# Chunked recurrence as products without the state, and a shorter weave of the first layer

### Which function is being tuned?

```python
def rwkv7_scan(r, decay, k, v, kk, a):
    def step(S, inp):
        r_t, w_t, k_t, v_t, kk_t, a_t = inp
        sa = jnp.einsum('bhvk,bhk->bhv', S, -kk_t)
        S = (S * w_t[:, :, None, :] + sa[..., None] * (kk_t * a_t)[:, :, None, :]
             + v_t[..., None] * k_t[:, :, None, :])
        return S, jnp.einsum('bhvk,bhk->bhv', S, r_t)
    ...

def rwkv7_group(p, ...):
    ...
    y = rwkv7_scan(r, decay, k, v, kk, a)
    mean = jnp.mean(y, axis=-1, keepdims=True)
    var = jnp.mean(jnp.square(y - mean), axis=-1, keepdims=True)
    y = (y - mean) * lax.rsqrt(var + RWKV_GN_EPS) * ln_w.reshape(H, N) + ln_b.reshape(H, N)
    y = y + jnp.sum(r * k * r_k, axis=-1, keepdims=True) * v
    return y.reshape(B, T, RWKV_WIDTH) * jax.nn.silu(gate)

def nsa_group(p, pos, ...):          # compressed, selected and window attention of four heads
    ...
    g = jax.nn.sigmoid(glog.reshape(B, T, Hn, N_BRANCH) + gate_b.reshape(Hn, N_BRANCH))
    o = g[..., 0:1] * o_c + g[..., 1:2] * o_s + g[..., 2:3] * o_w
    o = head_rms_norm(o, out_g.reshape(Hn, D))
    return o.reshape(B, T, NSA_WIDTH) * jax.nn.silu(gate)
```

### Which lines change?

`v` is transposed by a product with `ident - blk/64` instead of `ident`, which takes the mean over a head's 64 columns off it, so the mean product and the subtraction go. The columns `kx` of each chunk, transposed, and `u` (without the state) are joined in `KB`, and one set of products with the inverse (`ab`) makes `A` and `B` for all chunks. From these come `pt` (what takes a state to the next), `g` (what a state adds to the outputs) and then only three small state steps and two output steps. A part's rounds after the inverse go from 15 to 7. NSA's steps go from 11 rounds to 7, with the last two dense products placed behind the compressed scores. The gates and norm of NSA's first pair of heads (`nsa_out_*`) run beside the second pair instead of ahead of it.

```diff
 def inverse_tensor(K, M, pe, k, L):
+    for c in range(4):
+        done = tr(pe, M, b[:, c * 128:c * 128 + 128], L.KR(c, 0))
+    done.then_inc(*K.tell("pe", *k, "kx"))
...
+        if l == 1:
+            for c in range(4):
+                for h in range(2):
+                    at = c * 128 + h * 64
+                    done = mm(pe, b[:, at:at + 64], L.S4[c][h][:, 0:128], L.vt[:, at:at + 64], at == 0, True)
+            done.then_inc(*K.tell("pe", *k, "u"))
...
 def rwkv_tensor(K, M, pe, i, L):
+            if name == "vt":
+                done = mm(pe, b[:, cs], src[:, cs], sh.center, c == 0, True)
...
-    for c in range(4):
-        if c:
-            pe.wait_ge(*K.done("dve", *k, "M", c - 1))
-            mm(pe, b[:, 0:128], L.KR(c, 0), L.M[:, 0:128], True, False)
...
-        yield
-        pe.wait_ge(*K.done("act", *k, "u", c))
...
-        yield
-        pe.wait_ge(*K.done("act", *k, "xu", c))
...
-        yield
-    mm(pe, b, M.C("blk"), M.Y[i], True, True).then_inc(*K.tell("pe", *k, "mean"))
+    for z in range(2):
+        for j in range(4):
+            at = z * 512 + j * 128
+            done = mm(pe, b[:, j * 128:j * 128 + 128], L.XF[:, at:at + 128], L.KB[z][:, j * 128:j * 128 + 128],
+                      j == 0, True)
+        done.then_inc(*K.tell("pe", *k, "ab", z))
+    yield
+    state_tensor(K, pe, k, L, 0)
...
+    for c in (1, 2):
+        for h in range(2):
+            done = mm(pe, b[half(h), c * 64 - 64:c * 64], L.A(c, h), L.bt[:, c * 128 + h * 64:c * 128 + h * 64 + 64],
+                      c == 1, True)
+    done.then_inc(*K.tell("pe", *k, "pt"))
...
+    for c in (1, 2, 3):
+        for h in range(2):
+            done = mm(pe, b[half(h), c * 128 - 128:c * 128], L.A(c, h), L.S4[c][h][:, 384:512], c == 1, True)
+    done.then_inc(*K.tell("pe", *k, "g"))
+    yield
+    state_tensor(K, pe, k, L, 1)
+    outputs_tensor(K, pe, k, L, 0)
+    yield
+    state_tensor(K, pe, k, L, 2)
+    yield
+    outputs_tensor(K, pe, k, L, 1)
+    yield
+    mm(pe, b, M.C("blk"), L.tmp2, True, True).then_inc(*K.tell("pe", *k, "var"))
...
+def state_tensor(K, pe, k, L, c):
+    for h in range(2):
+        at = slice(c * 128 + h * 64, c * 128 + h * 64 + 64)
+        mm(pe, b[half(h), 0:64], L.kt[:, at], L.vt[:, at], True, False)
+        done = mm(pe, b[half(h), 0:64], L.bt[:, at], L.B(c, h), False, not c)
+    if c:
+        for h in range(2):
+            done = mm(pe, b[half(h), 0:64], L.PT[half(h), c * 64 - 64:c * 64], L.M[half(h), c * 64 - 64:c * 64],
+                      False, True)
...
+def outputs_tensor(K, pe, k, L, z):
+    for c in (2 * z, 2 * z + 1):
+        out = [b[half(h), c % 2 * 128:c % 2 * 128 + 128] for h in range(2)]
+        for h in range(2):
+            mm(pe, out[h], L.vt[:, c * 128 + h * 64:c * 128 + h * 64 + 64], L.S4[c][h][:, 128:256], c % 2 == 0, False)
+        for h in range(2):
+            done = mm(pe, out[h], L.B(c, h), L.S4[c][h][:, 384:512], False, not c)
+        if c:
+            for h in range(2):
+                done = mm(pe, out[h], L.M[half(h), c * 64 - 64:c * 64], L.KR(c, 1)[half(h), :], False, True)
...
 def nsa_tensor(K, M, pe):          # rounds of TensorE, in short
-    # kcv | q0, cmp | q1 | c2, ks | kw | vsw | turn vsw, gl | turn gl | cs | - | -
+    # kcv | q0, cmp | q1 | c2, gl | ks, turn gl, cs | kw | vsw (then turn vsw, in the heads' first round)
...
 def first_layer(rwkv, nsa, heads, out, memory, mem, then=(), norms=()):
     weave(*norms, chain(rwkv(0), rwkv(1)),
-          chain(both(chain(nsa(), heads(0), heads(1)), chain(memory(), mem(0), mem(1))), then, both(rwkv(2), rwkv(3))))
+          chain(both(chain(nsa(), heads(0), both(out(0), heads(1)), out(1)), chain(memory(), mem(0), mem(1))), then, both(rwkv(2), rwkv(3))))
```

More of the change, by code:

```diff
@@ L652, in lora_vector @@
     shifted_vector(K, M, v, ("wd",), 16, g.rt, g.wdad)
+    v.scalar_tensor_tensor(out=g.center, in0=M.C("blk"), scalar=-1.0 / 64, in1=M.C("ident"), op0=ALU.mult,
+                           op1=ALU.add).then_inc(*K.tell("dve", "center"))
     v.wait_ge(*K.done("act", "lam"))
@@ L711, in inverse_tensor @@
     done.then_inc(*K.tell("pe", *k, "ti"))
+    b = K.take(*k, "kx")
+    pe.wait_ge(*K.clear(*k, "kx"))
+    for c in range(4):
+        done = tr(pe, M, b[:, c * 128:c * 128 + 128], L.KR(c, 0))
+    done.then_inc(*K.tell("pe", *k, "kx"))
     yield
@@ L739, in inverse_tensor @@
         done.then_inc(*K.tell("pe", *k, "t", l))
+        if l == 1:
+            b = K.take(*k, "u")
+            pe.wait_ge(*K.clear(*k, "u"))
+            pe.wait_ge(*K.done("act", *k, "vt"))
+            for c in range(4):
[3 more added lines that the diff above has]
+            done.then_inc(*K.tell("pe", *k, "u"))
         if l < 5:
@@ L836, in inverse_scalar @@
     yield
+    columns_scalar(K, a, k, L, "kx")
     yield
@@ L843, in inverse_scalar @@
         yield
+        if l == 1:
+            columns_scalar(K, a, k, L, "u")
         if l < 5:
@@ L858, in inverse_scalar, with columns_scalar @@
     yield
+def columns_scalar(K, a, k, L, name):
+    a.wait_ge(*K.done("pe", *k, name))
+    for z in range(2):
+        to = L.KB[z].rearrange("p (j w q) -> p j w q", j=4, w=2)[:, :, 0 if name == "kx" else 1, :]
+        a.activation(to, r3(K.bank(*k, name)[:, z * 256:z * 256 + 256], 4), ACT.Copy).then_inc(
+            *K.tell("act", *k, name, frees=(*k, name)))
 def rwkv_tensor(K, M, pe, i, L):
@@ L890, in rwkv_tensor @@
         pe.wait_ge(*(K.done("dve", *k, "pv", "mix") if name == "vt" else K.done("pool", *k, made)))
+        if name == "vt":
+            pe.wait_ge(*K.done("dve", "center"))
         for c in range(4):
-            done = tr(pe, M, b[:, c * 128:c * 128 + 128], src[:, c * 128:c * 128 + 128])
+            cs = slice(c * 128, c * 128 + 128)
+            if name == "vt":
+                done = mm(pe, b[:, cs], src[:, cs], sh.center, c == 0, True)
+            else:
+                done = tr(pe, M, b[:, cs], src[:, cs])
         done.then_inc(*K.tell("pe", *k, name))
@@ L939, in rwkv_tensor @@
-    b = K.take(*k, "mean")
-    pe.wait_ge(*K.clear(*k, "mean"))
-    pe.wait_ge(*K.done("act", *k, "y", 3))
-    mm(pe, b, M.C("blk"), M.Y[i], True, True).then_inc(*K.tell("pe", *k, "mean"))
+    pe.wait_ge(*K.done("act", *k, "u"))
+    pe.wait_ge(*K.done("dve", *k, "XF"))
+    for z in range(2):
+        b = K.take(*k, "ab", z)
+        pe.wait_ge(*K.clear(*k, "ab", z))
+        for j in range(4):
[3 more added lines that the diff above has]
+        done.then_inc(*K.tell("pe", *k, "ab", z))
@@ new lines, in rwkv_tensor @@
+    yield
+    pe.wait_ge(*K.done("act", *k, "bt"))
+    pe.wait_ge(*K.done("act", *k, "ab", 0))
+    state_tensor(K, pe, k, L, 0)
+    pe.wait_ge(*K.done("dve", *k, "ab", 1))
+    b = K.take(*k, "pt")
+    pe.wait_ge(*K.clear(*k, "pt"))
+    for c in (1, 2):
+        for h in range(2):
+            done = mm(pe, b[half(h), c * 64 - 64:c * 64], L.A(c, h), L.bt[:, c * 128 + h * 64:c * 128 + h * 64 + 64],
+                      c == 1, True)
+    done.then_inc(*K.tell("pe", *k, "pt"))
+    b = K.take(*k, "g")
@@ new lines, in rwkv_tensor @@
+    pe.wait_ge(*K.clear(*k, "g"))
+    for c in (1, 2, 3):
+        for h in range(2):
+            done = mm(pe, b[half(h), c * 128 - 128:c * 128], L.A(c, h), L.S4[c][h][:, 384:512], c == 1, True)
+    done.then_inc(*K.tell("pe", *k, "g"))
+    yield
+    pe.wait_ge(*K.done("dve", *k, "pt"))
+    pe.wait_ge(*K.done("dve", *k, "M", 0))
+    state_tensor(K, pe, k, L, 1)
+    pe.wait_ge(*K.done("dve", *k, "G", 1))
+    outputs_tensor(K, pe, k, L, 0)
+    yield
+    pe.wait_ge(*K.done("dve", *k, "M", 1))
@@ L943, in rwkv_tensor @@
+    state_tensor(K, pe, k, L, 2)
+    yield
+    pe.wait_ge(*K.done("dve", *k, "G", 2))
+    pe.wait_ge(*K.done("dve", *k, "M", 2))
+    outputs_tensor(K, pe, k, L, 1)
     yield
@@ L945, in rwkv_tensor @@
     pe.wait_ge(*K.clear(*k, "var"))
-    pe.wait_ge(*K.done("act", *k, "y2"))
+    pe.wait_ge(*K.done("act", *k, "y", 1))
     mm(pe, b, M.C("blk"), L.tmp2, True, True).then_inc(*K.tell("pe", *k, "var"))
@@ L949, in rwkv_tensor @@
     yield
+def state_tensor(K, pe, k, L, c):
+    b = K.take(*k, "m", c)
+    pe.wait_ge(*K.clear(*k, "m", c))
+    for h in range(2):
[6 more added lines that the diff above has]
+                      False, True)
+    done.then_inc(*K.tell("pe", *k, "m", c))
+def outputs_tensor(K, pe, k, L, z):
+    b = K.take(*k, "y", z)
+    pe.wait_ge(*K.clear(*k, "y", z))
+    for c in (2 * z, 2 * z + 1):
[7 more added lines that the diff above has]
+                done = mm(pe, out[h], L.M[half(h), c * 64 - 64:c * 64], L.KR(c, 1)[half(h), :], False, True)
+    done.then_inc(*K.tell("pe", *k, "y", z))
 def rwkv_vector(K, M, v, i, L):
@@ L1012, in rwkv_vector @@
     yield from inverse_vector(K, M, v, k, L, i)
[L1013 to L1036, removed]
+    v.wait_ge(*K.done("pe", *k, "ab", 1))
+    v.tensor_copy(L.AB[1], K.bank(*k, "ab", 1)).then_inc(*K.tell("dve", *k, "ab", 1, frees=(*k, "ab", 1)))
+    yield
```

(110 more changed lines are left out.)

42 lines of the change are left out of this document (5 added, 37 removed).

### Where does the old version spend its time?

How to read it: one execution, slowest core, us unless ns; L and a number is a source line. 1 busy time by engine, 2 the same in 40 slices (tenths; PEclk the granted TensorE clock), 3 DMA queues, 4 the chain that set the end, 5 groups by cost and what they waited for, 6 DMA issues and landing times.

```text
span 2128.4 us, 28299 instructions
## 1 busy us (share of the span) xinstructions
PE 2017.5 (95%) x11400; PEld 1599.8 (75%) x11400; DVE 1096.6 (52%) x1900; ACT 874.4 (41%) x1569; POOL 75.2 (4%) x113
## 2 busy tenths in 40 slices
PE   7999898889899999999999999999999999999997
PEld 5766666767675679888888887667668978888886
DVE  7566577746466464454334354444565455343344
ACT  6235551344346353443223233565644344232232
POOL 1100012000000010000000000111000000000000
PEclk9989999999999999999999999999999999999999
DMA  6210011022220043122232222111124212232321
GB/s 214 89 41 31 20 60 40 3 99 94 70 70 21 20 139 120 63 96 99 92 104 93 98 94 84 60 46 54 50 79 129 100 62 97 99 99 91 103 94 70
DMA packets 54097, 169.63 MB, mean 80 GB/s; under 512 B 5776, under 2 KB 9424, under 8 KB 53968
## 3 DMA queue, kind: packets, MB, share of 16 engines
q1 hardware_dynamic: 53968, 167.82, 23.5%
HBM read 165.70 MB, written 2.10 MB: 79 GB/s over the span
## 4 chain that ended last, share of the span: by engine, by line
PE 62%; DVE 3%; ACT 2%; issue 1%; DMA 0%; SPq 0%; POOL 0%; DVEq 0%; ACTq 0%
PE ps L152 61%; PE ps L157 1%; DVE lo L218 1%; DVE lo L1469 0%; DVE wr L171 0%; DVE acc L233 0%; ACT hi L213 0%; DVE X L1550 0%; DVE X L1623 0%; DMA raw<-d_ev_w_out 0%; DMA raw<-d_sb_w_out 0%; ACT sa_sp L2205 0%; ACT sa_sp L2203 0%; ACT sb_sp L2205 0%; ACT sb_sp L2208 0%
## 5 line engine op out<-in xcount | busy, mean ns | idle before, releaser
L152 PE MATMUL ps<-hi,wr 128*128 128x512 f32 (+1 forms) x4616 | 1409.1, 385 | 43.7 <-DVE wr L171 26.5
L152 PEld LDWEIGHTS ps<-hi,wr 128*128 128x128 f32 x4616 | 859.0, 190 | 228.3 <-DVE wr L171 18.9
L152 PE MATMUL ps<-lo,wr 128*128 128x512 f32 (+1 forms) x2308 | 878.2, 381 | 0.0
L152 PEld LDWEIGHTS ps<-lo,wr 128*128 128x128 f32 x2308 | 438.4, 190 | 82.6 <-issue 3.1
L165 ACT ACTIVATE wr<-raw 128x1024 fp32r<-128x1024 f32 x293 | 308.1, 1053 | 361.2 <-PE ps L152 351.7
L171 DVE TENSOR_TENSOR wr<-raw,wr 128x1024 fp32r<-128x1024 f32 x293 | 359.9, 1228 | 2.1 <-ACT acc L226 1.8
L1534 DVE TENSOR_TENSOR X<-X,ps 128x512 f32<-128x512 f32 x80 | 55.0, 687 | 213.5 <-PE ps L152 213.5
L2088 ACT ACTIVATE mlp<-mlp 128x512 f32<-128x512 f32 x64 | 40.4, 632 | 208.0 <-DVE mlp L2071 208.0
L2071 DVE SCALAR_TENSOR_TENSOR mlp<-ps,R 128x512 f32<-128x512 f32 x64 | 44.3, 692 | 113.5 <-PE ps L152 106.5
L2074 DVE TENSOR_TENSOR lo<-mlp,hi 128x512 fp32r<-128x512 f32 x64 | 44.3, 692 | 87.5 <-ACT hi L2092 87.5
L213 ACT ACTIVATE hi<-X,pv 128x512 fp32r<-128x512 f32 x48 | 34.6, 721 | 99.5 <-DVE X L1534 78.4
(11 more groups left out here) (701 smaller groups left out, 1935.8 us busy)
## 6 DMA issues: line engine op xcount, KB each, us to landing
raw<-d_w SPq DMA_DIRECT2D x128, 512.0 KB, 3.4
raw<-d_wkv SPq DMA_DIRECT2D x32, 512.0 KB, 3.4
raw<-d_w_in SPq DMA_DIRECT2D x30, 512.0 KB, 3.5
raw<-d_sb_w_in SPq DMA_DIRECT2D x24, 512.0 KB, 3.4
raw<-d_ev_w_in SPq DMA_DIRECT2D x16, 512.0 KB, 3.5
raw<-d_wq SPq DMA_DIRECT2D x16, 512.0 KB, 3.4
raw<-d_wo SPq DMA_DIRECT2D x16, 512.0 KB, 3.4
X<-d_xT SPq DMA_DIRECT2D x16, 256.0 KB, 5.2
```

The costliest lines, as they stand in the source:

```text
L152: return pe.matmul(out, lhsT, rhs, start=start, stop=stop, skip_group_check=True)
```

### How fast was the old version?

| | us |
|---|---|
| median of 3 (lowest, highest) | 2129.1 (2123.0, 2129.35) |
| the profiled execution's own time | 2129.61 |
| span of its profile | 2128.4 |
| TensorE busy in the span | 2017.5 (95%) |
| VectorE busy | 1096.6 (52%) |
| ScalarE busy | 874.4 (41%) |
| TensorE busy, 30 to 460 us | 387.0 of 430, so 43.0 idle |
| of that idle, 140 to 260 us | 14.0 |
| of that idle, 300 to 340 us | 7.9 |
| of that idle, 380 to 400 us | 4.3 |

### What happened to the run time?

New time over old: 0.9959, so close to no change.

| | before | after |
|---|---|---|
| median (lowest to highest), 8 runs each | 2127.99 us (2122.65 to 2130.44) | 2118.36 us (2112.99 to 2122.15) |
| ratio, 95% interval | | 0.9959 (0.9945 to 0.9973) |
| second measurement, 20 and 12 runs | 2125.30 us | 2114.19 us, ratio 0.9954 (0.9934 to 0.9973) |
| the profiled execution's own time, first measurement | 2129.61 us | 2120.51 us |
| its span | 2128.4 us | 2119.2 us |

The whole program is 0.4% shorter. The first layer of the profiled execution ends 11.5 us sooner and its span is 9.2 us shorter, so the difference arose in the first layer. A start in a single trace is good to some microseconds only: a second trace of the same kernel after has the first output product at 445.29 us, 7.2 us sooner, with TensorE idle for 39.8 us.

The account below looks back on a forecast made before the run. TensorE was taken as the limit in most of the first layer, with 43 us idle from 30 to 460 us. 2129 less 1.5 (work), 3 (norm's tail) and 8 (waits) gave about 2117 us, range 2104 to 2131 us.

Parts of the forecast that it names:

- The total: Whole program: 2129 - 1.5 - 3 - 8 = about 2117 us; faster by over 0.3% given 0.70.
- its largest term: TensorE's waits in the first layer: a fifth of 43 us idle time won, 8 us.
- Work of TensorE: Replaced RWKV products in the first layer: 10.4 us a head before, about 10.0 after; with mean and centring, 1 to 2 us less.
- VectorE's and ScalarE's loads: First layer: both engines were said to keep about the same load.
- The end of the first layer: Norm's tail, 444.31 to 463.99 us: losing the mean product and a VectorE pass gives about 3 us.
- Waits: First layer: NSA's lane with the last two heads falls from about 75 rounds to 60, chunk steps stop waiting; 8 us.
- The chunk steps: RWKV's chunk loop: steps no longer wait for one another four times; part of the 8 us, no size of its own.
- The count of rounds: Lane of NSA and the last two heads: about 75 rounds to 60 with the same work; part of the 8 us.
- The way to the other side: First layer: VectorE's softmax, gates and weight halves coincide, stretches like 300 to 340 us double, 16 us back, 2133 us; slower 0.11.
- The prediction's remark: Before the dense products: most of 28.2 us of waits are VectorE's weight halves, which fewer rounds don't lighten.

### Why was the prediction right, and in what it was not?

The main cause of the measured gain: TensorE idles less before the first output product, 40.1 us in place of 47.0, because the chunk products of RWKV shorten the last stage of the first layer and NSA's shorter lane keeps that stage from starting later. With the chunk products alone the kernel took 2129.6 us against 2128.0 before (ratio 1.0018, 0.9998 to 1.0038); with the gates' new place alone 2122.8 against 2124.8 (0.9992, 0.9976 to 1.0008); with both of these 2111.9 against 2128.0 (0.9944, 0.9923 to 0.9966). With the chunk products and NSA's seven rounds, without the gates' new place, it took 2108.5 against 2125.3 (0.9922, 0.9894 to 0.9951). The full change took 2118.4 against 2128.0, and 2114.2 against 2125.3 in a second measurement. "At one clock" below is each kernel's time read at a mean granted clock of 0.98 from a straight line through the times and clocks of its runs: 2126.5 to 2126.9 us before, 2116.9 and 2117.2 with the full change.

The gain of 9 to 10 us at one clock can be split roughly. With the chunk products, the centred `v` and the shorter end, and eight empty rounds in each RWKV part so that its 36 rounds meet the other lane much as before, the kernel took 2122.3 us (0.9974, 0.9954 to 0.9994), 4.2 us less than before at one clock. The other 5 to 6 us come when RWKV's parts keep their 28 rounds and NSA's lane is shortened with them.

**The total.** 2117 us was forecast, 2118.4 measured; faster, as forecast. That they agree so well is partly luck: the sum took 12.5 us off 2129, where the medians fell by 9.6 on one measurement and 11.1 on the other, and its largest term stood on the wrong cause.

**Work of TensorE: 10.4 us of products in a part before and 10.0 after, so 1 to 2 us less in all.** (The prediction says head for a part of 128 columns, which holds two.) Not borne out. By the start-to-start times of the trace after, a part has 7.7 us of products behind the inverse (1.9 for `ab`, 1.2 for the first state, `pt` and `g`, 2.0, 0.65 and 1.9 for the rest), with some 2 us for `u`, 0.5 for the transposes and 0.3 more for the centred one: about 10.4, as much as was counted before the change. Busy time to the end of the first layer fell by 4.6 us in one pair of traces, but that doesn't show less work: with only the gates moved, and so the same products as before, it fell by 8.2 us in a trace whose granted clock was 0.984 in place of 0.979. The centred transpose alone, which saves a 1.1 us product and a pass of VectorE in each part, gave 2127.5 us, ratio 1.0005 (0.9987 to 1.0023): TensorE waited 19.2 us for VectorE's weight halves where it had waited 14.0. That VectorE's and ScalarE's loads stay was right (1096.6 and 1098.1 us, 874.4 and 872.6 us).

**The end of the first layer: 3 us for the mean product and a VectorE pass.** Borne out as a distance. From the last chunk product to the first output product it was 11.9 us (452.10 to 463.99), and is 8.1 (444.38 to 452.48): 3.8 us. As a gain by itself it is not shown: with the centred `v` alone that distance was 8.6 us, and the kernel was no faster (2127.5 us).

**Waits: 8 us, because the lane falls from 75 rounds to 60 and the chunk steps no longer wait.** Too large, and for the wrong reasons. TensorE's idle time up to the output product went from 47.0 to 40.1 us, 6.9, of which about 2.4 belong to the end (8.1 us idle from 440 us on before, 5.7 after). So it was about 4.5 us outside the end, where 8 were put.

- The chunk steps: before the change the trace has only two waits of TensorE inside the chunk loop, 1.0 and 1.5 us, both for a result that comes through ScalarE (`xu`), and the longer one lies in the end. Only 2.5 us of idle time could be won from it.
- The count of rounds doesn't carry the gain: the kernel with eight empty rounds in each RWKV part, 36 as before, was faster than the one without them (2122.3 against 2129.6 us). Rounds with nothing in them cost nothing that shows here. What rounds do is set which lane's stage meets which.
- Which stages meet: by counting `yield`s the lanes had about 72 and 75 rounds before, and with the chunk products alone 56 and 67. RWKV's part 1 then runs ahead beside NSA's second pair of heads, the heads end at 289.1 us in place of 256.2, and parts 2 and 3, which come behind them in the same lane, start their inverse 13 us later (393.4 against 380.0 us). That takes back 13 of the 16 us by which the stage after it became shorter (68.1 against 84.0 us; part of the 16 is part 1's work that had moved ahead). Delaying part 1 by eight empty rounds, nothing else, brought the heads' end back to 258.7, the inverse to 383.9 and the output product from 461.5 to 455.9 us. In medians that is 2125.5 us, not separable from before by itself (0.9994, 0.9975 to 1.0013); at one clock it is 5 us below the kernel without the delay. With the gates' new place added to the chunk products the heads ended at 266 to 268 us and the inverse started at 383 to 387 us. In the full change the lanes are 56 and 60 rounds, the heads end at 242 to 245 us and the inverse starts at 375 to 378 us.
- Where the idle time went: of TensorE's waits between 30 us and the output product, those for the memory attention's softmax and norm fell from 6.0 to 0.2 us, those for the tiles of the inverse from 6.4 to 3.0, and those inside the chunk loop from 2.5 to none.

**The way to the other side: VectorE's work packed together, 16 us back.** The mechanism is there, at a smaller size. At 300 to 340 us VectorE is busy 36.6 us in place of 32.4 and TensorE idle 10.1 in place of 7.9, and the waits for VectorE's weight halves grew by 5.2 us (14.0 to 19.2, from 30 to 445 us). The prediction's remark that fewer rounds don't lighten these waits was right. The crowded stretch goes with NSA's seven rounds: with them and the gates as before, VectorE is busy 35.9 us in it and TensorE idle 9.1; with the gates' new place and eleven rounds it is 31.9 us and 3.3 or 2.3 idle. The longer waits for weight halves take both pieces together: 12.9 us with the seven rounds only, 11.5 and 11.3 with the gates' place only, each beside the chunk products. But the centred `v` alone has 19.2 too, so they hang on what meets what and not on one piece.

**Left open.** The kernel without the gates' new place took 5.7 us less than the full change in the medians on one chip (2108.5 over 6 runs against 2114.2) and 3.5 at one clock, with intervals that overlap; that the gates' place costs time once NSA has seven rounds is likely, not shown. NSA's seven rounds without the chunk products were not tried, so it is not shown that they need the chunk products. The stages' starts come from one or two traces a kernel, and two traces of the full change differ by 7.2 us in the output product's start. Why the kernels with the gates' new place and eleven rounds get a mean clock of 0.983 to 0.985 was not taken apart.

### What carries over to other kernels?

Where several generators are woven in fixed turns, shortening one lane changes who meets whom in all the others: a part that gives nothing, or loses, alone can pay once the neighbouring lane is shortened as well. Before removing work from one lane, write down for each what it will run beside, and see in the timeline when the last stage starts, not only how long it takes; a cheap trial is a few empty rounds in one place. And when a change has three parts, measure combinations: here the fastest kernel measured is one that leaves a part of the change out.

### What did the runs show of the hardware?

**The granted clock makes the spread between runs.** The whole program is 15.7 us longer for each 0.01 less of mean granted clock (35 runs of the kernel before, times of 2114.84 to 2132.39 us, clocks of 0.976 to 0.986). A difference of 0.2% between two medians is no more than a clock of 0.979 beside one of 0.982. One wait shows how it comes about; TensorE in the kernel after:

```profile
311.12 0.39 PE L152 MATMUL ps<-lo,wr 128*128 128x512 f32 x1
311.35 0.39 PE L152 MATMUL ps<-hi,wr 128*128 128x512 f32 x1
316.70 0.76 PE L152 MATMUL ps<-hi,wr 128*128 128x512 f32 x1 [4.96 <-DVE wr L171]
317.26 0.63 PE L152 MATMUL ps<-lo,wr 128*128 128x512 f32 x1
```

Ahead of a wait of 5.0 us a product starts 0.23 us after the other; behind it, 0.42 us or more, for about 3 us. The granted clock is 1.00 from 300 to 311 us, 0.53 from 317 to 320 (near the level of 1.2 GHz) and 1.00 again, 2.4 GHz, from 320 to 324. An estimate from these distances: the wait cost its own length and about 1.5 us more. Behind the next wait, of 5.16 us, the products stand 0.42 us or more apart for 4.6 us (335.71 to 340.3; granted clock 0.50 from 335 to 340), which by the same estimate is about 2 us more.

**VectorE's weight half can take 1.9 times as long beside GpSimd.** VectorE, then GpSimd, in the kernel after:

```profile
315.33 1.22 DVE L171 TENSOR_TENSOR wr<-raw,wr 128x1024 fp32r<-128x1024 f32 x1
...
321.81 1.22 DVE L171 TENSOR_TENSOR wr<-raw,wr 128x1024 fp32r<-128x1024 f32 x1
...
333.29 2.28 DVE L171 TENSOR_TENSOR wr<-raw,wr 128x1024 fp32r<-128x1024 f32 x1
```

```profile
322.04 2.13 POOL L1179 TENSOR_TENSOR rb_k<-rb_k,rb_sg 128x512 f32<-128x512 f32 x1 [42.24 <-DVE rb_tmp L1061]
...
331.55 1.27 POOL L1179 TENSOR_TENSOR rc_k<-rc_k,rc_sg 128x512 f32<-128x512 f32 x1 [2.08 <-DVE rc_tmp L1061]
332.77 1.72 POOL L1180 TENSOR_TENSOR rc_a<-rc_a,rc_sg 128x512 f32<-128x512 f32 x1
334.45 1.70 POOL L1184 TENSOR_TENSOR rc_kr<-rc_kk,rc_Sx 128x256 f32<-128x256 f32 x1
```

The same subtraction takes 1.22 us alone and 2.28 us beside GpSimd's products, and TensorE waited 5.16 us for it, the longest of its waits for weight halves here. Not every overlap slows it: at 321.81 us it keeps its 1.22 us, and there GpSimd's product beside it takes 2.13 us, where the like product at 331.55 us takes 1.27. The Trainium skill, page "SBUF — State Buffer", section "Who interferes with whom", says that a VectorE instruction with two SBUF inputs contends with a GpSimd instruction that reads SBUF; both rows are of that kind, and the trace agrees, 2.28 against 1.22 us. It was so before the change too (2.05 us at 71.11 us, beside GpSimd), and no run here took GpSimd's products away.
